# Sums of squares: GpSimd adds all eight tiles before TensorE's one sum, and a new order of norms and shares in the sparse attention

**Profile.** How to read it: one execution, slowest core, us unless ns; L and a number is a source line. 1 busy time by engine, 2 the same in 40 slices (tenths; PEclk the granted TensorE clock), 3 DMA queues, 4 the chain that set the end, 5 groups by cost and what they waited for, 6 DMA issues and landing times.

```text
span 1803.7 us, 36070 instructions
## 1 busy us (share of the span) xinstructions
PE 1756.5 (97%) x14312; PEld 1698.3 (94%) x14312; DVE 1291.0 (72%) x1846; ACT 988.4 (55%) x1469; POOL 501.1 (28%) x504
## 2 busy tenths in 40 slices
PE   5999999999999999999999999999999999999998
PEld 4999999979999999999979999988999999689998
DVE  6787878889777577778966554797666646566665
ACT  4555566574544565446566444676544444854443
POOL 1222200061222232221133211293122184632221
PEclk9999999999999999999999999999999998999999
DMA  9878744628577647676825455422555554135551
GB/s 397 347 275 302 301 164 170 261 107 322 204 267 279 256 176 298 251 279 245 314 94 168 183 185 186 164 94 100 181 186 186 186 179 148 47 119 186 186 186 70
DMA packets 51927, 371.85 MB, mean 206 GB/s; under 512 B 5952, under 2 KB 6208, under 8 KB 6912
## 3 DMA queue, kind: packets, MB, share of 16 engines
q1 hardware_dynamic: 42432, 303.05, 45.8%
q0 software_dynamic: 9408, 67.64, 9.6%
HBM read 368.69 MB, written 1.05 MB: 205 GB/s over the span
## 4 chain that ended last, share of the span: by engine, by line
PE 81%; DVE 8%; ACT 4%; issue 3%; POOL 2%; DMA 2%; SPq 0%; POOLq 0%; DVEq 0%; ACTq 0%
PE gu L867 40%; PE acc L874 8%; PE acc L875 8%; PE acc L876 7%; PE gu L1439 2%; PE gu L874 2%; PE gu L876 2%; PE gu L875 2%; DVE w_lo L2190 2%; DVE mring L2205 2%; PE gu L1271 2%; DMA mring<-in_mods 1%; PE acc L1408 1%; ACT w_hi L1646 1%; POOL arena L830 1%
## 5 line engine op out<-in xcount | busy, mean ns | idle before, releaser
L2190 DVE TENSOR_TENSOR w_lo<-ring,w_hi 128x2048 fp32r<-128x2048 f32 x243 | 565.8, 2331 | 230.8 <-ACT w_hi L1646 230.7
L1646 ACT ACTIVATE w_hi<-ring 128x2048 fp32r<-128x2048 f32 x243 | 463.0, 1907 | 49.9 <-PE acc L876 45.4
L729 POOL TENSOR_TENSOR arena<-arena,rstd 128x512 f32<-128x512 f32 x132 | 210.7, 1596 | 812.1 <-ACT arena L1680 773.2
L867 PE MATMUL gu<-Hs_hi,w_hi 128*128 128x258 f32 (+1 forms) x2080 | 419.3, 283 | 0.7 <-DVE Hs_lo L2251 0.6
L867 PE MATMUL gu<-Hs_lo,w_hi 128*128 128x258 f32 (+1 forms) x2080 | 416.2, 282 | 0.0
L867 PE MATMUL gu<-Hs_hi,w_lo 128*128 128x258 f32 (+1 forms) x2080 | 415.7, 281 | 0.0
L867 PEld LDWEIGHTS gu<-Hs_hi,w_hi 128*128 128x128 f32 x2080 | 320.2, 189 | 1.6 <-DVE Hs_lo L2251 0.8
L867 PEld LDWEIGHTS gu<-Hs_hi,w_lo 128*128 128x128 f32 x2080 | 320.3, 189 | 0.0
L867 PEld LDWEIGHTS gu<-Hs_lo,w_hi 128*128 128x128 f32 x2080 | 320.0, 189 | 0.0
L875 PE MATMUL acc<-hid_lo,w_hi 128*128 128x256 f32 x1056 | 297.8, 282 | 0.0
L874 PE MATMUL acc<-hid_hi,w_hi 128*128 128x256 f32 x1056 | 296.4, 281 | 0.8 <-DVE hid_lo L2377 0.8
(11 more groups left out here) (423 smaller groups left out, 3095.2 us busy)
## 6 DMA issues: line engine op xcount, KB each, us to landing
ring<-in_weights SPq DMA_DIRECT2D x276, 1024.0 KB, 4.8
mring<-in_mods POOLq DMA_DIRECT2D x64, 1024.0 KB, 5.7
mring<-in_mods SPq DMA_DIRECT2D x8, 1024.0 KB, 8.9
con<-in_constants SPq DMA_DIRECT2D x1, 1152.0 KB, 14.6
X<-in_x SPq DMA_DIRECT2D x1, 1024.0 KB, 11.7
out<-X SPq DMA_DIRECT2D x1, 1024.0 KB, 3.9
cact<-in_c SPq DMA_DIRECT2D x1, 512.0 KB, 3.3
arena<-arena POOLq DMA_DIRECT2D x4, 128.0 KB, 2.3
```

The lines of the kernel that those rows point to most:

```text
L729: pool.tensor_tensor(both, both, row.unsqueeze(1).to_broadcast([P, 2, L]), ALU.mult).then_inc(scaled_ready, 1)
L867: ins = mm(dst, part, x_lo if i == 1 else x_hi, start=start and i == 0, stop=stop and i == 2, skip_group_check=True)
L1646: act.activation(w_hi[buffer_of(n0, s)][:, :], ring[:, n % RING, :], ACT.Copy).then_inc(hi_ready, 1)
L2190: dve.tensor_tensor(w_lo[b][:, :], ring[:, n % RING, :], w_hi[b][:, :].bitcast(F32), ALU.subtract).then_inc(split_ready, 1)
```

**Old kernel.**

| | before |
|---|---|
| median of 3 runs | 1803.81 us (1802.97 to 1804.19) |
| the profiled execution | 1805.45 us, span 1803.7 us |
| TensorE (PE) | busy 1756.5 us, 97% |
| VectorE (DVE) | busy 1291.0 us, 72% |
| ScalarE (ACT) | busy 988.4 us, 55% |
| GpSimd (POOL) | busy 501.1 us, 28% |
| granted TensorE clock, mean | 0.995 of full speed |
| chain that ended last | PE 81%, DVE 8%, ACT 4% |

**Task.**

```python
def rmsnorm(x, g):
    xf = x.astype(jnp.float32)
    y = xf * lax.rsqrt(jnp.mean(xf * xf, axis=-1, keepdims=True) + RMS_EPS)
    return (y * g.astype(jnp.float32)).astype(x.dtype)

def modulate(x, g, c_act, w, b):
    m = c_act @ w + b
    shift, scale, gate = jnp.split(m, 3, axis=-1)
    h = rmsnorm(x, g) * (1.0 + scale[:, None, :]) + shift[:, None, :]
    return h, gate[:, None, :]
...
    for i in range(DEPTH):
        h, g = modulate(x, norm_g[i, 0], c_act, mod_w[i, 0], mod_b[i, 0])
        x = x + 0.5 * g * swiglu(h, ffn_w_gate[i, 0], ffn_w_up[i, 0], ffn_w_down[i, 0])
        h, g = modulate(x, norm_g[i, 1], c_act, mod_w[i, 1], mod_b[i, 1])
...
        x = x + g * y
        h, g = modulate(x, norm_g[i, 2], c_act, mod_w[i, 2], mod_b[i, 2])
        x = x + 0.5 * g * swiglu(h, ffn_w_gate[i, 1], ffn_w_up[i, 1], ffn_w_down[i, 1])
...
def nsa_attention(h, w_in, q_g, kc_g, ks_g, kw_g, pe_k, pe_v, ck_w1, ck_w2, cv_w1, cv_w2, w_out):
...
    q = rmsnorm_2(heads(q, N_HEADS), q_g)
...
    k_cmp = rmsnorm_2(compress(kc_blk, pe_k, ck_w1, ck_w2), kc_g)
    v_cmp = compress(vc_blk, pe_v, cv_w1, cv_w2)
...
        s_c = jnp.einsum("bgrtd,bgnd->bgrtn", qn, k_cmp) * scale
        p_c = masked_softmax(s_c, cmp_end[None, :] <= pos[:, None])
        o_c = jnp.einsum("bgrtn,bgnd->bgrtd", p_c.astype(v_cmp.dtype), v_cmp)
...
        return gt[..., 0:1] * o_c + gt[..., 1:2] * o_s + gt[..., 2:3] * o_w
```

**Patch.** FFN_ADDS and ADDED both become 7: at the nine entries GpSimd adds all the squared tiles into the first, and TensorE sums that one. In the sparse attention the inverses of the first four head groups are taken on VectorE ahead of the scaling of the compressed keys and not behind it; the transposes of the shares stand within the last projection, behind the third unit's scores, in two banks that it doesn't write; ScalarE copies them ahead of that projection's values; and the first output of the attention waits for those values as well.

```diff
@@ -509,8 +509,8 @@
         SPLIT_NSA = (0, 1, 2, 3, 6, 7, 10, 11, 12, 13, 14, 15, 16, 17)
         HEAD_ORDER = (2, 3, 1, 0, 4, 5)
 
-        FFN_ADDS = 5
-        ADDED = 4
+        FFN_ADDS = KD - 1
+        ADDED = KD - 1
         BARE_NORMS = ("ssm", "moba", "nsa")
 
         def hidden_tile(s):
@@ -1192,6 +1192,7 @@
                             pe.wait_ge(pair_free, state["free"])
                         if t == 0 and a["cmp"] is not None:
                             pe.wait_ge(cmp_ready, 1)
+                            pe.wait_ge(pair_free, state["free"])
                         pe.wait_ge(pt_ready, base["u"] + t + 1)
                         tile, cmp = a["tile"], a["cmp"]
                         pairs = 1 if cmp is None else 2
@@ -1500,6 +1501,18 @@
                         rows = slice(k % 2 * HD, (k % 2 + 1) * HD)
                         ins = mm(bank[rows, 0:L], z[:, k, :], w, start=(k < 2), stop=(k >= 14), skip_group_check=True)
                     ins.then_inc(slot_done, 2)
+
+                def turn_shares():
+
+                    pe.wait_ge(vcmp_ready, 1)
+                    pe.wait_ge(pair_free, state["free"])
+                    pe.wait_ge(cmp_shared, 1)
+                    for g in range(4):
+                        bank = misc if g >= 2 else up[:, (state["free"] - 1) % 2, :]
+                        for tt in range(2):
+                            ins = pe.transpose(bank[:, (2 * (g % 2) + tt) * P:(2 * (g % 2) + tt + 1) * P],
+                                               pc[:, tt, g * P:(g + 1) * P], ident)
+                    ins.then_inc(cmp_turned, 1)
 
                 def turn_compressed(s, c):
 
@@ -1572,15 +1585,8 @@
                 ins.then_inc(cmp_scored, 1)
                 project(12, values=True, within={2: lambda: spread(4), 4: lambda: head_sums(5),
                                                  6: lambda: first_scores(0), 7: lambda: spread(5)})
-                project(13, values=True, within={2: lambda: first_scores(1), 6: lambda: first_scores(2)})
-                pe.wait_ge(vcmp_ready, 1)
-                pe.wait_ge(pair_free, state["free"])
-                pe.wait_ge(cmp_shared, 1)
-                for g in range(4):
-                    for tt in range(2):
-                        ins = pe.transpose(up[:, g // 2, ((g % 2) * 2 + tt) * P:((g % 2) * 2 + tt + 1) * P],
-                                           pc[:, tt, g * P:(g + 1) * P], ident)
-                ins.then_inc(cmp_turned, 1)
+                project(13, values=True, within={2: lambda: first_scores(1),
+                                                 6: lambda: (first_scores(2), turn_shares())})
                 attention(units, UNITS["nsa"], Pb_nsa, NSA_START)
                 state["split"] = s0 + SPLIT_NSA.index(14)
                 project_parts(n0, 14, O_hi, O_lo)
@@ -2119,10 +2125,11 @@
                 values(n0 + 12, 0)
                 raise_scores(0, UNITS["nsa"], Pb_nsa, negated=True)
                 raise_scores(1, UNITS["nsa"], Pb_nsa, negated=True)
+                act.wait_ge(cmp_turned, 1)
+                for a, bank in enumerate((up[:, (state["free"] - 1) % 2, :], misc)):
+                    ins = act.activation(PC[:, 2 * a:2 * a + 2, :].rearrange("p g t -> p (g t)"), bank, ACT.Copy)
+                ins.then_inc(cmp_ready, 1)
                 values(n0 + 13, L)
-                act.wait_ge(cmp_turned, 1)
-                act.activation(PC.rearrange("p g t -> p (g t)"), up[:, :, :].rearrange("p a t -> p (a t)"),
-                               ACT.Copy).then_inc(cmp_ready, 1)
                 raise_scores(2, UNITS["nsa"], Pb_nsa, negated=True)
                 attention(pairs_nsa(), UNITS["nsa"], Pb_nsa, out=n0, started=NSA_START)
                 split(17)
@@ -2867,6 +2874,7 @@
                 dve.tensor_copy(kcmp, acc[:, 2, 0:30]).then_inc(kcmp_ready, 1)
                 split(11)
                 split(12)
+                inverses(0, 4)
                 dve.wait_ge(kcmp_ready, 1)
                 dve.wait_ge(kcroot_ready, 1)
                 link(dve.reciprocal(kroot[:, 0:30], kroot[:, 0:30]))
@@ -2880,7 +2888,6 @@
                         op0=ALU.mult, op1=ALU.mult)
                 ins.then_inc(kdiag_ready, 1)
                 dve.wait_ge(kdiag_ready, 1)
-                inverses(0, 4)
                 take(6, 10, KS)
                 dve.wait_ge(hidv_ready, 1)
                 hr = hidr.rearrange("p m (g r n) -> p m g r n", g=4, r=4)
```

**After the run.** The kernel needs nearly the same time, 0.32% more.

| | before | after |
|---|---|---|
| median | 1803.91 us (1800.77 to 1804.61, 6 runs) | 1810.08 us (1806.75 to 1812.15, 6 runs) |
| ratio after/before, 95% interval | | 1.0032 (1.0022 to 1.0043) |
| profiled execution, span | 1803.7 us | 1806.8 us |
| TensorE busy | 1756.5 us | 1746.8 us |
| GpSimd busy | 501.1 us | 532.6 us |

The change made the kernel slower by 0.32%, some 6 us; about 1795.8 us had been forecast. TensorE's work did shrink, by 9.7 us, and the span grew all the same.

A forecast was written before the change was run, and what follows sets the result against it. TensorE, busy 97% of the span, was taken to bound the kernel nearly everywhere; 6.5 us from sums plus 2 us from sparse attention made 8.5, of which 8 was kept: 1795.8 us, 8 times in 10 between 1792.5 and 1800.0.

The forecast's parts named there:

- the price of the added adds: At the entries, GpSimd finishes two or three more adds of 0.74 us each behind the last squares.
- 8.5 us of shorter sums: TensorE sums one tile: about 0.9 us less at five feed-forward entries, 1.36 us at three others; 4.4 + 4.1 us.
- its own losses: TensorE waits for late adds: some 0.6 us at two feed-forward entries, 0.2 us at three others; about 6.5 us remains.
- The first feed-forward: Its entry waits for its modulation vectors anyway, so nothing was counted there.
- The new order in the sparse attention: Sparse attention: removes TensorE's 0.98 us stop before the transposes and most of a 1.1 us wait; counted 2 us.
- The forecast's own bad case: Adds over 2 us behind TensorE at all eight entries, sparse attention's tables and swaps delayed: near 1808 us; slower 0.03.

**Why the prediction was wrong.**

It forecast 1795.8 us, faster; the kernel took 1810.08 us and became slower by 0.32% (0.22 to 0.43).

**The main cause: GpSimd's last two adds run beside VectorE's split of the weights, and the second of them takes 2.59 us and not 0.74 us.** The step that failed is the price of the added adds: the prediction gave each of them 0.74 us, as the earlier ones show it, and concluded that TensorE would wait 0.6 us at two entries, 0.2 us at three and not at all at the others. The last two squares become ready just when VectorE turns to splitting the next weight slot, a subtraction with two operands in SBUF. At seven of the eight later entries the pair of adds took 3.46 to 3.77 us and not 1.6 us, and TensorE waited 11.9 us in all: 2.0 to 2.3 us at five entries, 0.7 and 0.8 us at two. With the split beside the adds cut to 16 of 2048 columns, the pair took 1.61 to 1.92 us at the seven entries that the cut reached (at six of them it had been slow) and 3.47 us at the one that kept the whole split; the waits fell to 0.2 us or none at the seven and stayed at 2.30 us at the one; and the kernel took 1797.54 us, 0.65% less than the change. A plain longer chain of adds doesn't explain that; two engines that hold each other up do, and the splits show it too: two took 5.57 us beside the adds and 4.49 us alone.

By the rows, the one that begins first holds up the other. Single adds and splits of the changed kernel's timeline, in the block attention's pair and in the last feed-forward's, the only one of the eight that stayed fast:

```profile
841.08 2.59 POOL L696 TENSOR_TENSOR H<-H 128x256 f32<-128x256 f32 x1
...
840.25 2.83 DVE L2197 TENSOR_TENSOR w_lo<-ring,w_hi 128x2048 fp32r<-128x2048 f32 x1
...
1615.82 0.74 POOL L713 TENSOR_TENSOR arena<-arena 128x256 f32<-128x256 f32 x1
...
1615.88 2.83 DVE L2197 TENSOR_TENSOR w_lo<-ring,w_hi 128x2048 fp32r<-128x2048 f32 x1
```

In the block attention the second add begins 0.83 us into the split and ends 0.59 us behind it. In the last feed-forward it begins 0.06 us ahead of the split and keeps its 0.74 us; there the split takes 2.83 us, and the next one, without an add beside it, 2.28 us. With nine products of zeros in three of the waits the second add of the fifth feed-forward's pair, too, began 0.06 us ahead of the split: it took 0.73 us, and TensorE didn't wait for the adds there, where it had waited 0.8 us. The Trainium skill, "SBUF — State Buffer", states in the section "Who interferes with whom" that a VectorE instruction with two SBUF inputs contends with a GpSimd instruction that reads SBUF, and in the section "Summary: rules for kernel authors" that the second of the two to issue is blocked until the first is done; the trace agrees at both places, with the 2.59 us of the add in the one and the 2.83 us of the split in the other.

The profile before had this to read. A GpSimd instruction of the same kind, the elementwise product of two tiles with 512 columns, in the second feed-forward (timeline of the kernel before, GpSimd and then VectorE):

```profile
458.77 3.11 POOL L729 TENSOR_TENSOR arena<-arena,rstd 128x512 f32<-128x512 f32 x1 [9.21 <-DVE rstd L2259]
463.96 1.20 POOL L729 TENSOR_TENSOR arena<-arena,rstd 128x512 f32<-128x512 f32 x1 [2.08 <-ACT arena L1680]
...
458.61 2.23 DVE L2190 TENSOR_TENSOR w_lo<-ring,w_hi 128x2048 fp32r<-128x2048 f32 x1
...
452.54 4.49 DVE L2190 TENSOR_TENSOR w_lo<-ring,w_hi 128x2048 fp32r<-128x2048 f32 x2
```

It takes 3.11 us beside a split and 1.20 us without one, and the splits from 452.54 us on stand exactly where the two new adds would fall. A row of the adds' own size stood at the sparse attention's entry, two elementwise operations on tiles of 256 columns:

```profile
1450.12 3.29 POOL L745 TENSOR_TENSOR arena<-con,vec 128x256 f32<-128x256 f32 x2
...
1450.24 2.70 DVE L2190 TENSOR_TENSOR w_lo<-ring,w_hi 128x2048 fp32r<-128x2048 f32 x1
```

After the change the same two fall behind the split and take 1.30 us. The prediction took an add's duration from where it ran alone.

**The saving on TensorE was sized by what TensorE drops, and not by what it waits for next.** The prediction counted 8.5 us of shorter sums (two thirds of 1.46 us five times and three quarters of 1.84 us three times are 9.0 us), of which its own losses, twice 0.6 and three times 0.2 us, leave 6.7 us, and not 6.5. With the late adds taken out (six of eight tiles summed, one tile on TensorE), the eight entries gave back 4.44 us: at five of them TensorE then waited 0.48 to 0.74 us for the low part of the second weight slot, since VectorE's split ended when it did before. About half of what was counted had stood in a time in which TensorE would have waited anyway. That kernel took 1796.57 us, 0.24% less than the one with the same new order and the old sums.

**The first feed-forward was counted as free.** It isn't: seven adds end at 23.8 us and not five at 20.1 us, the seventh takes 2.59 us beside a split as well, and TensorE's sum begins 3.75 us later. VectorE's sums for the modulation, which have two SBUF inputs too, took 1.74 us once in place of 1.22 us. The regular weight slots, those that are split, began 1.24 us later, at 42.64 us. How much of that the late adds cost isn't shown: with only six tiles summed, and the adds done at 20.2 us, the slots still began at 42.21 us, 0.81 us later than before.

**The clock was left out.** Behind the 2 us waits at the state-space mixer and the block attention the granted clock stood at 1.2 GHz for 3.4 us, in both profiles with these waits, and in none of the five in which these waits were missing, short or filled; by the granted clock (0.83 over 10 us) that is 1.7 us each, by the number of products (73 where 85 or 86 ran) 1.4 to 1.5 us. In the median of the times filling the waits gave nothing that could be told, so this share is worked out from the traces and not shown in the times.

**The new order in the sparse attention came out about as counted.** The prediction counted 2 us for two waits of TensorE, 1.1 us for ScalarE's hidden rows and 0.98 us ahead of the transposes; alone the order measured 0.12% less, 2.2 us (0 to 4.3), and both waits are gone. The two profiles by themselves would have given it 6.2 us, the wrong size, because the one of before happened to hold 10.2 us at the lower clock there, which the old order doesn't have every time.

**The sum.** With the sums alone, in the old order, the kernel was 9.4 us slower (6.3 to 12.4). Its own trace has 5.8 us more at the eight entries, regular slots that begin 0.97 us later at the first feed-forward, and 1.7 us of clock at each of two entries: 10.2 us. The order takes back 2.2 us. The forecast's own bad case, adds that end over 2 us behind TensorE's arrival at all eight entries and a GpSimd that is late for the sparse attention's tables, came true by half: the adds ended 2 us late at five of eight entries, and TensorE waited for none of the tables. It was held unlikely (0.03) on the add's duration alone.

**What to carry to other kernels.**

Before work is moved to GpSimd, look up what VectorE does at the very time at which it would run: if it has two operands in SBUF, take GpSimd's duration from a row in which both ran and VectorE began first, and not from one in which it was alone. Work at the tail of a chain (the last tiles) is worth handing over only if the helper ends before the bottleneck arrives; what is ready early can be added for nothing, what is ready last is better left where it is. And what a bottleneck engine drops is worth only as much as its next input is early.

**What had not been expected of the hardware.**

Behind a wait of 2.0 us and sums of one column TensorE's granted clock fell to 1.2 GHz for 3.4 us, at the same two entries in both profiles. Behind waits of 2.3 and 2.0 us at the second and third feed-forward, with sums of 256 columns, it stayed at 1.00 in these two profiles, and behind the one of 2.30 us that was left with the split cut; but in the run with the other waits filled it fell at the second feed-forward. Low stretches in the convolution and once in the sparse attention (3.4 to 10.2 us) come and go between executions, and a comparison of two single profiles stage by stage holds them: here 5.1 us of a difference of 6.2 us.
